# A two-layer hybrid decoder step: no barrier between mixing and feed-forward, three blocks' norm sums inside mixing, and VectorE adding the last block's second tiles

## The chip, the cores and the metric

The kernel runs on the 8 cores of one Trainium2 chip, the same program on each, with different data. Nothing is exchanged between cores. The metric is the device time of the slowest core in microseconds, lower is better.

## The reference

Two layers, each over 2048 prompt tokens of one batch element and 64 sample tokens (16 sequences of 4) per core, D_MODEL 1024:

```python
def _layer(x, attn_fn, h0_re, h0_im, p):
    z = _rmsnorm(x, p['norm1_g']) @ p['w_in']
    q, k, v, u, g = jnp.split(z, [o1, o2, o3, o4], axis=-1)
    q = _rmsnorm(q..., p['q_norm_g']); k = _rmsnorm(k..., p['k_norm_g'])
    attn, k_state, v_state = attn_fn(q, k, v, p['attn_sinks'])     # window of 128 keys
    ssm, h_re, h_im = _s5_branch(u, h0_re, h0_im, p)               # diagonal SSM, GELU, GLU
    g_attn, g_ssm = jnp.split(sigmoid(g + p['b_gate']), 2, axis=-1)
    x = x + (g_attn * (attn @ p['w_attn_o']) + g_ssm * (ssm @ p['w_ssm_o'])) @ p['w_out']
    hdn = relu(_rmsnorm(x, p['norm2_g']) @ p['w_up'])              # 1024 -> 4096
    return x + (hdn * hdn) @ p['w_down'], ...                      # 4096 -> 1024
```

The RMS norm divides each token's column by the root of the mean of its squares. The second norm of a layer, `norm2`, reads the x that mixing has just finished.

## The kernel before, in words

The residual stream stays on chip as `X`, 128 partitions x 8 tiles x 2112 tokens, in float32. Tokens are columns. They are worked in four blocks: blocks 0 to 2 have 512 tokens, block 3 has 576 (512 and the 64 sample tokens), which is cut in two column groups of 256 and 320, since a PSUM bank holds 512 float32 (`subs_of`). Each layer has a mixing part (`block(l, b)` for b = 0 to 3) and a feed-forward part (`ffn(l)`). Each engine has a program of its own, written out by hand in order; semaphores tie them together. Weights come through a ring of six 512 KB buffers (`wr`) that GpSimd's queue refills; a buffer's refill waits for its last matmul.

A mixing block on TensorE (`block` in `pe_program`, L810): the q and k projections with the sums of their norms, v, attention scores and values head by head, among which the previous block's `out` tiles are computed; then 8 tiles `ga` (the attention gate), 8 tiles `ao` (attention output), 4 tiles `u` of the next block, the gate tiles `gs`, four `glu` tiles, and 8 tiles `so` (the SSM output). Six of the eight `gs` tiles (EARLY = 6) stand before `glu`; the last two stand between the `so` tiles. Before `glu` TensorE waits for turns of the GELU output by DMA (32 partitions at a time), UP to UY (`yg_in`), issued by SyncE and GpSimd. In block 3 these have sample parts besides, and so have the turns of u into UP (`turn_u`).

The mix of tile i: VectorE multiplies the gate by the `so` product into `TX` (`a_RSq` in the trace), and GpSimd adds that to `GA` (`mix`, L2022). In block 3 both column groups go this way. GA then feeds `out`, and VectorE adds the product to X (`residual`). In block 3 `out` stands at the very end of mixing.

Each matmul group takes the PSUM bank that `bank_table` gives it, in turn among nb banks, nb = (5, 4, 6, 6) for the four blocks. It waits until the bank's last user is done (`claim`).

A token norm has three steps: ScalarE squares a tile of X into `SQ` (`sq_piece`, L1042), TensorE sums over partitions by a matmul with a constant matrix (`square_sums`, L650), eight tiles to a bank; ScalarE takes logarithm and exponential of the sums for the inverse root (`rs`, L1050 and L1053) into `RS`; VectorE multiplies X by gain and root (`norm`, L1391) into `XN` or, in feed-forward, also `b_XN`.

Between the two parts each engine drains and waits for all five (`fence`, L499). The feed-forward runs 40 units: 8 chunks of 512 hidden columns x 5 column groups (three of 512 tokens, two of 288). TensorE's order is up(0), up(1), dn(0), up(2), dn(1), up(3) and so on: an up unit is 4 groups of 8 matmuls, a down unit 8 groups of 4. ScalarE applies ReLU (L1326), GpSimd squares (L2046), VectorE adds the down product to X. The sums of the second norm are taken here: block 0's before up(0), block 1's after up(0), block 2's after up(1), block 3's after up(2), each followed by root and norm:

```python
for x in range(len(FUNITS) + 1):
    if x < len(FUNITS):
        ...
        if c == 0 and s < 4:
            w.wait_ge(xn_done, 8 * n.up("norms"))
        ...
        if c == 0 and s < 3:
            norm2(s + 1)
```

Of the kernel before, what the change touches and what calls it, by code (L numbers as in the profile page):

```python
# [23 lines left out]
FENCED = 5  # L24
# [84 lines left out]
EARLY = 6  # L109


def mixing_items(l):
# [12 lines left out]
    for b in range(4):  # L125
# [23 lines left out]
        yield from tiles(b, "gs", range(EARLY))  # L149
        yield from tiles(b, "glu", range(4))  # L150
        yield from tiles(b, "so", range(EARLY))
        for i in range(EARLY, 8):
            yield from tiles(b, "gs", [i])
            yield from tiles(b, "so", [i])
# [22 lines left out]
def make_plan():  # L177
# [3 lines left out]
    for l in range(L):  # L181
# [18 lines left out]
        for kind, x, j in ffn_items(l):  # L200
# [4 lines left out]
            for piece in range(8 if kind == "n2" else 1):  # L205
                count += 1
                num[l, 9, kind, x, piece if kind == "n2" else j] = count
# [17 lines left out]
def bank_table():  # L225
# [4 lines left out]
    for b in range(4):  # L230
        nb = (5, 4, 6, 6)[b]
# [25 lines left out]
def build_program():  # L257
# [41 lines left out]
    with stack:  # L299
# [33 lines left out]
        def scope(prefix, shapes):  # L333
# [22 lines left out]
            XN2=([128, 8, 1600], BF16), H0=([128, 4, 512], BF16), H1=([128, 4, 512], BF16), R0=([128, 512], BF16),  # L356
            R1=([128, 512], BF16), BX0=([128, 16, 128], F32), Bi=([128, 2, 256], F32), Ci=([128, 2, 256], F32)))
# [48 lines left out]
        fence_in = sem("fence_in")  # L406
# [31 lines left out]
        up_in2 = sem("up_in2")  # L438
        sqh_done = sem("sqh_done")
# [46 lines left out]
        mix_done = sem("mix_done")  # L486
        res_done = sem("res_done")
# [24 lines left out]
        def sp_program(sp):  # L512
# [23 lines left out]
            def turn_u(b):  # L536
# [5 lines left out]
                for i in range(2):  # L542
                    for d in range(4):
                        sp.dma_start(out=UP[32 * d:32 * d + 32, i::4, 0:128],
                                     in_=u_home(b)[32 * i:32 * i + 32, :, 128 * d:128 * d + 128]).then_inc(up_in, 16)
                        if b == 3:
                            sp.dma_start(out=UP[32 * d:32 * d + 32, i::4, 128:144],
                                         in_=u_home(b)[32 * i:32 * i + 32, :, 512 + 16 * d:528 + 16 * d]).then_inc(up_in, 16)

            for l in range(L):  # L550
# [51 lines left out]
                fence(sp, n)  # L602
# [19 lines left out]
        def pe_program(pe):  # L622
# [87 lines left out]
            def ssm_sample():  # L710
                claim(6)
# [98 lines left out]
            def block(l, b):  # L810
# [75 lines left out]
                for i in range(8):  # L886
# [49 lines left out]
                for i in range(EARLY):  # L936
                    if i % 2 == 0:
                        Wg = weights(8)
                    gate(i)
                Wl = weights(4)  # L940
# [18 lines left out]
                if b == 3:  # L959
                    w.wait_ge(mix_done, n.up("mix", 16))  # L960
# [7 lines left out]
            def ffn(l):  # L968
                Hf = [B["H0"], B["H1"]]

                def x2(blk, k, o, wd):
                    return XNS[0][:, k, 0:512] if blk == 0 else B["XN2"][:, k, o - 512:o - 512 + wd]

                def norm2(blk):
                    for piece in range(8):
                        square_sums(piece, subs_of(blk), [6, 7])

                W = {}
                norm2(0)
                for x in range(len(FUNITS) + 1):  # L980
                    if x < len(FUNITS):
# [6 lines left out]
                        for j in range(4):  # L988
# [3 lines left out]
                            occ[i % 3] = (relu_done, i)  # L992
# [1239 lines left out]
```

## Time and profile before

| | |
|---|---|
| median of 3 runs | 2161.39 us (2159.17 to 2206.15) |
| the profiled execution | 2155.02 us |
| its span on core 3, the slowest | 2153.9 us (cores 2143.3 to 2153.9) |
| TensorE busy in the span | 1849.4 us, 86% |
| VectorE, ScalarE, GpSimd busy | 1165.7, 723.2, 625.4 us |
| granted TensorE clock, mean | 0.930 to 0.936 on the eight cores |

The span runs from the first to the last instruction of a core; the profiled execution takes 1.1 us more. A granted clock of 1.00 is TensorE's full 2.4 GHz, 0.50 is 1.2 GHz; a stretch's mean lies between. Line numbers are those of the kernel before. In the rows, PE is TensorE, DVE VectorE, ACT ScalarE, POOL GpSimd, SP SyncE; "POOLq" and the like are an engine's queue of instructions that count as no work. What stands in brackets behind a row is the engine's idle time before it and who ended it.

### The profile page before, as it was taken

To read this page: it belongs to the slowest core of one execution; us is meant where nothing else is said; L and a number is where in the kernel's file an instruction comes from. 1 tells how busy PE (TensorE), PEld (TensorE's weight loads), DVE (VectorE), ACT (ScalarE), POOL (GpSimd) and SP (SyncE) were. 2 spreads that over 40 slices of the span, in tenths; PEclk is the share of its full clock that TensorE was granted. 3 is DMA by queue.
4 is the path that set the end of the run, shared out by engine and by line. 5 is a ranking of instruction groups with operands and counts; after the bars stand their busy time and mean duration, and the time that the engine had idled before them with its cause. 6 is when DMAs were issued, how large, how long until landed. Compare 5 with 4: busy or idle time off the path is not lost.

```text
span 2153.9 us, 33633 instructions; the slowest of 8 cores (2143.3 to 2153.9 us)
## 1 busy us (share of the span) xinstructions
PE 1849.4 (86%) x10878; PEld 1018.9 (47%) x10878; DVE 1165.7 (54%) x2240; ACT 723.2 (34%) x1226; POOL 625.4 (29%) x857
## 2 busy tenths in 40 slices
PE   4668888878658999999997989897875799999998
PEld 1433444447513555565553444454652255555554
DVE  6474767567324457643454676775653334443444
ACT  6443635353142121113226454534422211111111
POOL 3004141411311353433331232324141133333332
PEclk9589999998978999999997999999997899999999
DMA  9527643443430245544102334334324022222214
GB/s 230 141 56 185 167 118 108 119 107 98 96 79 1 50 82 86 88 79 69 40 23 76 100 117 115 120 109 117 99 79 104 0 40 40 40 40 40 39 21 162
DMA packets 83464, 187.39 MB, mean 87 GB/s; under 512 B 32608, under 2 KB 35808, under 8 KB 83232
## 3 DMA queue, kind: packets, MB, share of 16 engines
q0 software_dynamic: 43568, 143.85, 29.4%
q1 hardware_dynamic: 39728, 41.40, 6.3%
q8 instruction: 94, 1.54, 0.3%
q14 instruction: 74, 0.61, 0.1%
HBM read 214.17 MB, written 36.73 MB: 116 GB/s over the span
## 4 chain that ended last, share of the span: by engine, by line
PE 64%; DVE 15%; ACT 7%; issue 7%; DMA 2%; SPq 2%; POOL 1%; POOLq 1%; DVEq 0%; ACTq 0%
PE PS L640 57%; DVE a_Ma L1388 2%; ACT SQ L1042 1%; DVE b_XN L1391 1%; DVE XN L1391 1%; PE PS L650 1%; DMA a_UY<-a_UP 1%; DVE a_Xc L1597 1%; POOLq L499 1%; DVE a_Mb L1388 1%; DVE a_GA L1388 1%; PE PS L752 1%; PE PS L676 1%; ACT a_Xc L1036 1%; SPq L581 1%
## 5 line engine op out<-in xcount | busy, mean ns | idle before, releaser
L1388 DVE TENSOR_TENSOR X<-X,PS 128x512 f32<-128x512 f32 (+2 forms) x720 | 425.8, 594 | 490.1 <-PE PS L640 477.8
L640 PE MATMUL PS<-XN,wr 128*128 128x512 bf16 (+2 forms) x2512 | 508.4, 357 | 49.4 <-DVE XN L1391 27.7
L640 PE MATMUL PS<-b_H,wr 128*128 128x512 bf16 (+1 forms) x2560 | 486.7, 349 | 24.0 <-DVE X L1388 24.0
L2046 POOL TENSOR_TENSOR b_H<-b_R 128x512 bf16<-128x512 bf16 (+1 forms) x320 | 290.4, 908 | 670.3 <-ACT b_R L1326 662.7
L1326 ACT ACTIVATE b_R<-PS 128x512 bf16<-128x512 f32 (+1 forms) x320 | 167.2, 523 | 771.2 <-PE PS L640 765.5
L640 PEld LDWEIGHTS PS<-XN,wr 128*128 128x128 bf16 x2512 | 245.7, 100 | 276.3 <-issue 76.7
L640 PE MATMUL PS<-b_XN,wr 128*128 128x288 bf16 (+1 forms) x2048 | 362.0, 335 | 14.8 <-DVE b_XN L1391 14.8
L640 PEld LDWEIGHTS PS<-b_H,wr 128*128 128x128 bf16 x2560 | 250.4, 99 | 246.9 <-issue 46.9
L640 PEld LDWEIGHTS PS<-b_XN,wr 128*128 128x128 bf16 x2048 | 201.3, 98 | 166.9 <-issue 20.9
L1964 POOL DMA_DIRECT2D wr<-wab x154 | 82.4, 537 | 501.3 <-PE PS L640 406.1
L640 PE MATMUL PS<-a_GA,wr 128*128 128x512 bf16 (+2 forms) x640 | 130.3, 356 | 4.8 <-POOL a_GA L2026 4.8
L640 PE MATMUL PS<-a_UY,wr 128*128 128x512 bf16 (+2 forms) x352 | 82.6, 389 | 34.6 <-DMA a_UY<-a_UP 22.0
L2026 POOL TENSOR_TENSOR a_GA<-a_GA,a_RSq 128x512 bf16<-128x512 bf16 (+1 forms) x80 | 86.4, 1099 | 68.1 <-DVE a_RSq L1388 66.9
L650 PE MATMUL PS<-SQ,oned 128*128 128x512 bf16 (+2 forms) x160 | 55.2, 391 | 56.4 <-ACT SQ L1042 47.2
L1042 ACT ACTIVATE SQ<-X 128x512 bf16<-128x512 f32 (+1 forms) x128 | 77.1, 634 | 57.3 <-POOLq L499 44.7
L640 PE MATMUL PS<-a_R,wr 128*128 128x256 bf16 (+1 forms) x448 | 80.2, 334 | 10.3 <-DVE a_GA L1388 6.7
L640 PEld LDWEIGHTS PS<-a_GA,wr 128*128 128x128 bf16 x640 | 60.7, 100 | 54.7 <-issue 15.1
L1597 DVE TENSOR_TENSOR_SCAN a_Xc<-MAGT,a_Ma 128x512 bf16<-128x512 f32 x64 | 83.5, 1308 | 3.4 <-DVE a_Ma L1388 0.3
L1185 ACT ACTIVATE a_PT<-PS 128x1024 bf16<-128x1024 f32 x64 | 65.2, 1019 | 49.4 <-PE PS L740 47.3
L1391 DVE SCALAR_TENSOR_TENSOR b_XN<-X,par,RS 128x512 bf16<-128x512 f32 (+1 forms) x48 | 33.4, 767 | 87.2 <-ACT RS L1053 87.2
L1391 DVE SCALAR_TENSOR_TENSOR XN<-X,par,RS 128x512 bf16<-128x512 f32 (+1 forms) x80 | 59.6, 778 | 26.1 <-ACT RS L1053 25.8
L640 PEld LDWEIGHTS PS<-a_UY,wr 128*128 128x128 bf16 x352 | 35.9, 105 | 76.5 <-issue 45.2
(210 smaller groups left out, 1825.1 us busy)
## 6 DMA issues: line engine op xcount, KB each, us to landing
wr<-wab POOLq DMA_DIRECT2D x154, 512.0 KB, 4.2
wr<-wf POOLq DMA_DIRECT2D x64, 512.0 KB, 7.0
wr<-wa POOLq DMA_DIRECT2D x22, 512.0 KB, 11.6
wab<-wr SPq DMA_DIRECT2D x22, 512.0 KB, 12.6
wab<-wa POOLq DMA_DIRECT2D x22, 512.0 KB, 6.0
yt<-X SPq DMA_DIRECT2D x3, 2048.0 KB, 7.8
X<-xt SPq DMA_DIRECT2D x2, 2048.0 KB, 32.5
X<-xt SPq DMA_DIRECT2D x1, 2304.0 KB, 20.5
```

What stands on the lines that cost most here:

```text
L499: e.drain().then_inc(fence_in, 1)
L640: mm = pe.matmul(out, lhsT=lh, rhs=rh, start=(i == 0), stop=(i == m))
L650: mm = pe.matmul(PSUM[:, bank, 0:wd], lhsT=oned[:, :], rhs=SQ[piece % 2][:, o:o + wd], start=(piece == 0), stop=(piece == 7))
L1042: act.activation(out=SQ[piece % 2][:, 0:wd], in_=X[:, piece, c0:c0 + wd], func=AF.Square).then_inc(sq_done, 1)
L1185: act.activation(out=PT[:, h % 2, 0:1024], in_=PSUM[:, 2:4, :].rearrange("p a c -> p (a c)"), func=AF.Exp).then_inc(exp_done, 1)
L1326: act.activation(out=B["R%d" % (j % 2)][:, 0:wd], in_=PSUM[:, i % 3, 0:wd], func=AF.Relu).then_inc(relu_done, 1)
L1388: return dve.tensor_tensor(out=out, in0=a, in1=b, op=o)
L1391: return dve.scalar_tensor_tensor(out=out, in0=a, scalar=s, in1=b, op0=o0, op1=o1)
L1597: dve.tensor_tensor_scan(out=Xg[:, c, :], data0=mt, data1=Ma[:, c, :], initial=0.0, op0=ALU.mult, op1=ALU.add).then_inc(g_done, 1)
L1964: pool.dma_start(out=WR[li % RING][:, :], in_=src).then_inc(w_in[li % RING], 16)
L2026: pool.tensor_tensor(out=GA[:, i, o:o + wd], in0=GA[:, i, o:o + wd], in1=TX[x % 2][:, 0:wd], op=ALU.add).then_inc(mix_done, 1)
L2046: pool.tensor_tensor(out=B["H%d" % (x % 2)][:, j, 0:wd], in0=R[:, 0:wd], in1=R[:, 0:wd], op=ALU.mult).then_inc(hf_done, 1)
```

## The change

1. The fence goes. Each engine walks from mixing into feed-forward by its ordinary semaphores. SyncE waits for the last `out` product before it loads the next layer's tables.
2. The squares and sums of the second norm move: block 0's into the `ga` phase of mixing block 2 (bank 5), block 1's into that of block 3 (bank 5), block 2's among the `gs` tiles of block 3 (bank 7, `LATE_SUMS`), block 3's into up(0) (two pieces behind each of its four groups). Block 0's root is taken at the start of block 3, the roots of blocks 1 and 2 at its end, into buffers of their own (`RS1`, `RS2`).
3. VectorE norms tile i of block 0 right behind the residual of tile i of block 3's `out`; blocks 1 and 2 follow, block 3's norm stands behind the down products of unit 0.
4. In block 3 all eight `gs` tiles stand before `glu` (`early(3)` = 8); banks nb = (5, 4, 5, 5).
5. In block 3 GpSimd adds the first column group only; VectorE adds the second (320 columns) itself, one tile late (`mix_second`).
6. Block 3's turn of u: SyncE and GpSimd issue the eight main parts first and the eight sample parts behind them, with a semaphore of their own; TensorE waits for the main parts only.

```diff
-EARLY = 6
+def early(b):
+    return 8 if b == 3 else 6
+LATE_SUMS = ((), (0,), (1,), (2,), (3,), (4,), (5,), (6, 7))
...
-            if b < 2:
-                yield (b + 2, "ss", i, 0)
+            yield (b + 2, "ss", i, 0) if b < 2 else (9, "n2", b - 2, i)
...
-        nb = (5, 4, 6, 6)[b]
+        nb = (5, 4, 5, 5)[b]
...
-                fence(sp, n)
+                w.wait_ge(mm_done, NUM[l, 3, "out", 7, 1])
...
+                    else:
+                        square_sums(i, subs_of(b - 2), [5])
...
-                for i in range(EARLY):
+                for i in range(early(b)):
                     if i % 2 == 0:
                         Wg = weights(8)
                     gate(i)
+                    if b == 3:
+                        for piece in LATE_SUMS[i]:
+                            square_sums(piece, subs_of(2), [7])
...
-                    w.wait_ge(mix_done, n.up("mix", 16))
+                    w.wait_ge(mix_done, n.up("mix", 8))
+                    w.wait_ge(mixd_done, 8 * (l + 1))
...
-                norm2(0)
...
+                            if x == 0:
+                                for piece in (2 * j, 2 * j + 1):
+                                    square_sums(piece, subs_of(3), [6, 7])
...
-                        if c == 0 and s < 3:
-                            norm2(s + 1)
...
-                fence(pe, n)
-                occ.clear()
...
-            def rs(num7, subs, banks):
+            def rs(num7, subs, banks, dst=RS, after=None):
...
+            def sq_final(l, blk, piece):
+                w.wait_ge(res_done, 40 * l + (8 * (blk + 1) if blk < 3 else 26 + 2 * piece))
+                sq_piece(NUM[l, 9, "n2", blk, piece], blk, piece)
...
-                if b < 3 and not first:
+                if b == 3:
+                    rs(NUM[l, 9, "n2", 0, 7], subs_of(0), [5])
+                elif not first:
                     rs(NUM[l, b + 1, "ss", 7, 0], subs_of(b + 1), sum_banks(b + 1))
...
+                if b == 3:
+                    w.wait_ge(yg_done, 5 + 17 * l + 12)
+                    rs(NUM[l, 9, "n2", 1, 7], subs_of(1), [5], RSN[1], 0)
+                    rs(NUM[l, 9, "n2", 2, 7], subs_of(2), [7], RSN[2], 0)
...
+                def mix_second(i):
+                    o, wd = subs[1]
+                    w.wait_ge(mixs_done, 40 * l + 26 + 2 * i)
+                    tt(GA[:, i, o:o + wd], GA[:, i, o:o + wd], SG[i % 2][:, 0:wd], ALU.add).then_inc(mixd_done, 1)
...
+                        if si == 1 and i > 0:
+                            mix_second(i - 1)
...
+                    mix_second(7)
+                    w.wait_ge(hs_out, 16 * (l + 1))
                     for i in range(8):
                         residual(3, i)
+                        norm2(l, 0, [i])
...
-                norm2(0)
-                norm2(1)
+                norm2(l, 1)
+                norm2(l, 2)
                 for x, (c, s) in enumerate(FUNITS):
                     blk, o, wd = FSUBS[s]
-                    if c == 0 and s < 2:
-                        norm2(s + 2)
+                    if x == 1:
+                        norm2(l, 3)
```

TensorE at the seam of layer 0, first before, then after. `a_GA` is the mixed input of `out`, `SQ,oned` a sum of squares, `XN` and `b_XN` the normed x that `up` reads, `b_H` the hidden activations that `down` reads:

```order
L640 MATMUL PS<-a_GA,wr 128x256 x8
L640 MATMUL PS<-a_GA,wr 128x320 x8
L650 MATMUL PS<-SQ,oned 128x512 x8
L640 MATMUL PS<-XN,wr 128x512 x32
L650 MATMUL PS<-SQ,oned 128x512 x8
L640 MATMUL PS<-b_XN,wr 128x512 x32
```

```order
L653 MATMUL PS<-a_GA,wr 128x256 x8
L653 MATMUL PS<-a_GA,wr 128x320 x8
L653 MATMUL PS<-XN,wr 128x512 x8
L663 MATMUL PS<-SQ,oned 128x256
L663 MATMUL PS<-SQ,oned 128x320
```

The sums between `out` and up(0), and between up(0) and up(1), are gone; those of block 3 stand inside up(0), twice behind each group.

VectorE in the last mixing block of layer 0, first before, then after, two tiles of the mix and one tile of `out`. `a_RSq<-a_PT,PS` is gate times `so`, `a_GA<-a_GA,a_RSq` the add, `X<-X,PS` the residual, `XN<-X,par,RS` a norm tile:

```order
L1388 TENSOR_TENSOR a_RSq<-a_PT,PS 128x256
L1388 TENSOR_TENSOR a_RSq<-a_PT,PS 128x320
...
L1388 TENSOR_TENSOR X<-X,PS 128x256
L1388 TENSOR_TENSOR X<-X,PS 128x320
L1391 SCALAR_TENSOR_TENSOR XN<-X,par,RS 128x512 x8
```

```order
L1417 TENSOR_TENSOR a_RSq<-a_PT,PS 128x256
L1417 TENSOR_TENSOR a_GA<-a_GA,a_RSq 128x320
L1417 TENSOR_TENSOR a_RSq<-a_PT,PS 128x320
...
L1417 TENSOR_TENSOR X<-X,PS 128x256
L1417 TENSOR_TENSOR X<-X,PS 128x320
L1420 SCALAR_TENSOR_TENSOR XN<-X,par,RS 128x512
```

The second add, GpSimd's before, stands between the two products of the next tile, and the eight norm tiles of block 0 stand one by one behind the residuals.

## Rows read from the trace of the kernel before

**Rows 1.** Spans and mean granted TensorE clock by core

```profile
core 3: 2153.9 us, clock 0.932
```

**Rows 2.** Busy time of stretches, feed-forward; columns: PE, PEld, DVE, ACT, POOL, PEclk, DMA share, GB/s

```profile
720.00:1150.00 430.00, 420.69 (x2354) 231.12 (x2353) 220.43 (x392) 104.48 (x188) 160.73 (x200) 0.98 0.36 66
...
1760.00:2153.00 393.00, 387.75 (x2184) 211.65 (x2182) 166.25 (x280) 69.59 (x134) 130.36 (x157) 1.00 0.23 53
```

**Rows 3.** The same view: both openings of feed-forward, both ends of mixing

```profile
589.80:695.20 105.40, 69.87 (x266) 27.82 (x266) 37.77 (x56) 33.50 (x60) 16.17 (x18) 0.77 0.17 41
1628.40:1736.10 107.70, 67.74 (x266) 27.28 (x266) 37.86 (x56) 33.28 (x59) 16.17 (x18) 0.79 0.13 29
529.20:574.00 44.80, 30.73 (x231) 22.31 (x228) 17.76 (x56) 12.21 (x26) 22.47 (x37) 0.89 0.29 78
1571.60:1612.60 41.00, 29.64 (x232) 22.37 (x229) 17.84 (x56) 12.11 (x26) 22.48 (x37) 0.92 0.31 84
```

**Rows 4.** Who waited for whom from 590 to 696 us: total, times, longest

```profile
DVE b_XN L1391 <- ACT RS L1053: 43.4, 3, 15.1
...
ACT SQ L1042 <- POOLq L499: 21.8, 1, 21.8
```

**Rows 5.** TensorE in order of time, opening of feed-forward in layer 0

```profile
573.99 15.84 PE L640 MATMUL PS<-a_GA,wr 128*128 128x256 bf16 x128 [2.38 <-POOL a_GA L2026]
...
684.37 4.08 PE L640 MATMUL PS<-b_XN,wr 128*128 128x288 bf16 x32
688.29 7.07 PE L640 MATMUL PS<-b_H,wr 128*128 128x512 bf16 x32
695.20 4.08 PE L640 MATMUL PS<-b_XN,wr 128*128 128x288 bf16 x32
```

**Rows 6.** VectorE in order of time: a product, residuals, and two norms

```profile
555.02 0.29 DVE L1388 TENSOR_TENSOR a_R<-a_UY,a_RSq 128x256 bf16<-128x256 bf16 x1 [0.46 <-ACT a_RSq L1289]
...
588.85 0.42 DVE L1388 TENSOR_TENSOR X<-X,PS 128x256 f32<-128x256 f32 x1 [0.39 <-PE PS L640]
589.94 0.49 DVE L1388 TENSOR_TENSOR X<-X,PS 128x320 f32<-128x320 f32 x1 [0.67 <-PE PS L640]
602.65 5.39 DVE L1391 SCALAR_TENSOR_TENSOR XN<-X,par,RS 128x512 bf16<-128x512 f32 x8 [12.23 <-ACT RS L1053]
...
670.95 5.92 DVE L1391 SCALAR_TENSOR_TENSOR b_XN<-X,par,RS 128x576 bf16<-128x576 f32 x8 [13.25 <-ACT RS L1053]
```

**Rows 7.** TensorE in order of time, last mixing block: gs, glu, so

```profile
529.20 6.04 PE L640 MATMUL PS<-XN,wr 128*128 128x256 bf16 x48
...
551.36 6.48 PE L640 MATMUL PS<-a_UY,wr 128*128 128x256 bf16 x32 [9.86 <-DMA a_UY<-a_UP]
559.44 6.07 PE L640 MATMUL PS<-a_R,wr 128*128 128x256 bf16 x48 [1.61 <-DVE a_R L1388]
```

**Rows 8.** ScalarE in order of time: gate sigmoids, squares of block 1

```profile
534.85 3.35 ACT L1278 ACTIVATE a_PT<-PS,par 128x256 bf16<-128x256 f32 x8
...
602.46 1.13 ACT L1042 ACTIVATE SQ<-X 128x512 bf16<-128x512 f32 x2
```

**Rows 9.** GpSimd in order of time: adds of block 2 and of block 3

```profile
423.15 4.47 POOL L2026 TENSOR_TENSOR a_GA<-a_GA,a_RSq 128x512 bf16<-128x512 bf16 x4
...
560.79 3.56 POOL L2026 TENSOR_TENSOR a_GA<-a_GA,a_RSq 128x256 bf16<-128x256 bf16 x5 [17.42 <-DVE a_RSq L1388]
```

**Rows 10.** VectorE in order of time: a product with GpSimd idle, and with it adding

```profile
375.00 0.69 DVE L1388 TENSOR_TENSOR a_Ma<-a_Xc,PH 128x1024 bf16<-128x1024 bf16 x1
...
424.41 0.69 DVE L1388 TENSOR_TENSOR a_RSq<-a_PT,PS 128x512 bf16<-128x512 bf16 x1 [3.94 <-POOL a_GA L2026]
...
426.12 2.06 DVE L1388 TENSOR_TENSOR a_Ma<-a_Xc,PH 128x1024 bf16<-128x1024 bf16 x1
```

**Rows 11.** TensorE in order of time, u tiles in block 2

```profile
395.40 2.12 PE L640 MATMUL PS<-XN,wr 128*128 128x256 bf16 x16 [1.84 <-DVE a_GA L1388]
```

**Rows 12.** ScalarE in order of time, start of block 3

```profile
438.92 1.28 ACT L1141 ACT_TABLE_LOAD   x1
```

More of the change, by code:

```diff
@@ L23 @@
 TWO_PI = 2.0 * math.pi
-FENCED = 5
 RING = 6
@@ L148, in mixing_items @@
             yield from tiles(b + 1, "u", range(4))
-        yield from tiles(b, "gs", range(EARLY))
+        for i in range(early(b)):
+            yield from tiles(b, "gs", [i])
+            if b == 3:
+                for piece in LATE_SUMS[i]:
+                    yield (9, "n2", 2, piece)
         yield from tiles(b, "glu", range(4))
-        yield from tiles(b, "so", range(EARLY))
-        for i in range(EARLY, 8):
+        yield from tiles(b, "so", range(early(b)))
+        for i in range(early(b), 8):
             yield from tiles(b, "gs", [i])
@@ L204, in make_plan @@
                 continue
-            for piece in range(8 if kind == "n2" else 1):
-                count += 1
-                num[l, 9, kind, x, piece if kind == "n2" else j] = count
+            count += 1
+            num[l, 9, kind, x, j] = count
             if kind != "n2":
@@ L381, in build_program, with gate_home @@
         xc_flat = [Xc[i][:, :, :].rearrange("p a b -> p (a b)") for i in range(2)]
+        GS2 = [xn_flat[0][:, 2048 + 576 * i:2624 + 576 * i] for i in range(2)]
         GS1 = {b: [xc_flat[1][:, 0:512], xc_flat[1][:, 512:1024]] if b < 3 else xc_flat for b in range(4)}
+        def gate_home(b, i):
+            return GS0[i] if i < 4 else GS1[b][i - 4] if i < 6 else GS2[i - 6]
         H0b = Mb[:, 0, :].rearrange("p (c n) -> p c n", c=2)
@@ L934, in branch @@
                         dense((b, "so", i, si), [(cols(Ws, i, k, 4), rhs[k]) for k in range(4)], wd, "mixs", mixs_done)
-                for i in range(EARLY):
+                for i in range(early(b)):
                     if i % 2 == 0:
@@ L971, in x2 @@
                 def x2(blk, k, o, wd):
[L972 to L976, printed above, removed]
+                    if blk in (0, 3):
+                        return XNS[blk // 3][:, k, o - 512 * blk:o - 512 * blk + wd]
+                    return B["XN2"][:, k, o - 512:o - 512 + wd]
                 W = {}
-                norm2(0)
                 for x in range(len(FUNITS) + 1):
@@ L1241, in block @@
                         sq_piece(NUM[l, b + 2, "ss", i, 0], b + 2, i)
+                    else:
+                        sq_final(l, b - 2, i)
                     for si, (o, wd) in enumerate(subs):
@@ L1277, in block @@
                         w.wait_ge(mm_done, num("gs", i, si))
-                        act.activation(out=(GS0[i] if i < 4 else GS1[b][i - 4])[:, o:o + wd], in_=PSUM[:, BANK[b, "gs", i, si], 0:wd], func=AF.Sigmoid,
+                        act.activation(out=gate_home(b, i)[:, o:o + wd], in_=PSUM[:, BANK[b, "gs", i, si], 0:wd], func=AF.Sigmoid,
                                        bias=p_col(P_BG, l, 16, 8 + i)).then_inc(gs_out, 1)
@@ L1293, in block @@
                 base = n.at("gs")
-                for i in range(EARLY, 8):
+                for i in range(early(b), 8):
                     for si, (o, wd) in enumerate(subs):
@@ L1346, in ffn @@
                             rs(NUM[l + 1, 0, "ss", 7, 0], subs_of(0), sum_banks(0))
-                    if c == 0 and s < 3:
-                        squares(s + 1, range(2, 8))
-                        rs(NUM[l, 9, "n2", s + 1, 7], subs_of(s + 1), [6, 7])
+                    if x == 0:
+                        rs(NUM[l, 9, "n2", 3, 7], subs_of(3), [6, 7], RSN[3], n.at("norms") - 2)
             tables_first(0)
@@ L1391, in stt, with norm @@
                 return dve.scalar_tensor_tensor(out=out, in0=a, scalar=s, in1=b, op0=o0, op1=o1)
-            def norm(dst, blk, gcol, tiles=range(8)):
+            def norm(dst, blk, gcol, tiles=range(8), root=RS):
                 c0, wd = 512 * blk, width_of(blk)
@@ L2022, in mix @@
                 def mix(i):
-                    for o, wd in subs_of(b):
-                        x = n.up("mix")
-                        w.wait_ge(mixs_done, x)
-                        pool.tensor_tensor(out=GA[:, i, o:o + wd], in0=GA[:, i, o:o + wd], in1=TX[x % 2][:, 0:wd], op=ALU.add).then_inc(mix_done, 1)
+                    o, wd = subs_of(b)[0]
+                    x = n.up("mix", ns)
+                    T = TX[i % 2]
+                    w.wait_ge(mixs_done, x - ns + 1)
+                    pool.tensor_tensor(out=GA[:, i, o:o + wd], in0=GA[:, i, o:o + wd], in1=T[:, 0:wd], op=ALU.add).then_inc(mix_done, 1)
                 for i in range(8):
```

106 lines of the change are left out of this document (62 added, 44 removed).

## The prediction

> **What bounds the kernel now.** I read the cores first: all run alike, core 3 ends last [rows 1], so one core's trace stands for all. Then busy time by stretch. In the long feed-forward stretches TensorE is busy 420.7 of 430 us and 387.8 of 393 us at a granted clock of 0.98 and 1.00 [rows 2]: nothing but fewer matmuls would shorten them. At each opening of feed-forward it is otherwise. From the end of `out` to the start of up(4), 105.4 us in layer 0 and 107.7 us in layer 1, TensorE is busy 69.9 and 67.7 us, at a clock of 0.77 and 0.79 [rows 3]. The list of waits says why: VectorE waited 43.4 us in three waits for the roots of ScalarE, and ScalarE 21.8 us, across `out` and the barrier, before its first square could start [rows 4]. Each of the four norms is a chain of squares, sums, root and eight VectorE tiles, with TensorE cold or idle beside it. The two ends of mixing, from the first `gs` tile to the first `out` group, take 44.8 and 41.0 us with some 30 us of TensorE work [rows 3].
>
> **The opening of feed-forward, after.** Until up(4) starts, TensorE must do six units of 512 tokens (up 0 to 2, down 0 to 2) and one of 288. At full clock a 512 unit takes 695.20 - 688.29 = 6.91 us, the 288 unit 688.29 - 684.37 = 3.92 us [rows 5]; together 41.5 + 3.9 = 45.4 us. Block 3's sums add 16 matmuls of 256 or 320 columns, by `out`'s 15.84 us for 128 such [rows 5] 2.0 us. Ahead of up(0) stands the tail of `out`: the last residual, 0.49 us, and block 0's last norm tile, 5.39 / 8 = 0.67 us [rows 6], with handovers 1.4 us. VectorE keeps up during `out`: 0.42 + 0.49 + 0.67 = 1.58 us a tile [rows 6] against 15.84 / 8 = 1.98 us of TensorE [rows 5]. Sum 48.8 us.
>
> Does anything else hold TensorE there? ScalarE needs per up group of 1.73 us two squares (1.13 us for a pair of 512 columns [rows 8], some 1.3 for 576) and a ReLU of 0.6; TensorE takes 1.73 + 0.5 us, so they are level and the cost is 0 to 3 us over up(0); I take 0. The norms of blocks 1 and 2 take 5.39 us each [rows 6]: done 5.4 and 10.8 us after block 0's, where up(1) starts at about 8.9 and up(2) at 22.7 us. Block 3's norm, 5.92 us [rows 6], follows unit 0's down products at 23.5 us, ends at 29.4 us, and up(3) starts at 36.5 us. So 48.8 us against 105.4 and 107.7: **-56.6 and -58.9, together -115.5 us**. The drain and the wait for it are within this.
>
> **The end of the last mixing block.** Two `gs` tiles, 2.01 us each (48 matmuls, three tiles, 6.04 us), move from between the `so` tiles to ahead of `glu`, where TensorE stood 9.86 us for the DMAs in layer 0 [rows 7]. But block 2's sums now stand among them, and the first waits for ScalarE's square, which is queued behind the sigmoids of gates 0 and 1. ScalarE begins those at 534.85 [rows 8], so the first sum runs at about 536.4; TensorE is done with gates 0 and 1 at 533.2. From the first gate to `glu`: 8 x 2.01 = 16.1, sums 8 x 0.22 = 1.8, wait 3.1, a colder clock behind it 1.0; 22.0 us. In layer 0 that is the 22.2 us that the DMAs took to arrive anyway (551.36 - 529.20). `glu` and its tail, 559.44 - 551.36 = 8.1 us at a low clock [rows 7], come behind a busy TensorE and should take 5.7. The `so` tiles take 6.07 / 6 = 1.0 us each [rows 7].
>
> Then the adds. Before, GpSimd made 16 at 3.56 / 5 = 0.71 us [rows 9], and everybody waited for it: `out` began 573.99 - 559.44 = 14.6 us after `so` [rows 5, 7]. Now it makes eight, and VectorE per tile two products of 0.42 and 0.49 us (the form of the residuals, PSUM and SBUF in) and an add of two SBUF operands. That add the trace does not show; the same form with 256 columns took 0.29 us [rows 6] when GpSimd was idle. Against it: a VectorE operation with both inputs in SBUF took 2.06 us while GpSimd added, 0.69 us when it didn't, and one with a PSUM input took 0.69 us beside it [rows 9, 10]. So such an add waits while GpSimd works. VectorE finishes the first product and can begin its add at once, before GpSimd hears of the product by semaphore; if it wins each time, a tile costs 0.33 us more and the stage about 1.05 x 8 + 1.4 = 9.8 us; if it loses each time, 0.7 us more again, 15.4 us. I take 9.8, nearest to the idle row.
>
> The Trainium skill, SBUF — State Buffer, section Who interferes with whom, says that a VectorE instruction with two SBUF inputs and a GpSimd instruction that reads SBUF exclude each other, and that the order of issue decides. By that rule the whole sum rests on who issues first, between the two figures above, which the trace's rows agree with.
>
> From first gate to `out`: 22.0 + 5.7 + 9.8 = 37.5 us against 44.8 and 41.0 [rows 3]: **-7.3 and -3.5, together -10.8 us** (from +1 to -14).
>
> **What it costs.** In block 2, 8 sums of 0.22 us enter the `ga` phase. A little later TensorE waits on VectorE (1.84 us at 395.40 for a bank of the mix [rows 11]), so part is hidden, but a GELU sigmoid behind `ga` 4 comes 1.1 us later. One bank fewer makes the u tiles wait for one mix tile more, about 1.3 us, which postpones the DMA chain that follows. In block 3 the same sums, about 1.1 us. Together 3.4 us a layer, bounds 0 and 6: **+6.8**. In return ScalarE takes the root of block 0 at the start of block 3, where it idles, and loads the logarithm's table with it; before, that load of 1.28 us stood on the path behind the last GpSimd add [rows 12]. With one bank order more favourable: **-3.0** (0 to -4). Block 3's turn of u in two parts lets TensorE go on sooner by up to 1.7 us, but VectorE then waits 3.94 us for GpSimd, whose adds stand behind its 16 issues as before [rows 10]: 0.
>
> The SyncE wait in place of the barrier has only the next layer's tables and two cache copies behind it; nobody needs them before unit 3. The ring's refills keep their distance: up(0)'s two weights are issued when the last add is done, 16 us before they are read.
>
> **Sum.** 2155.0 - 115.5 - 10.8 + 6.8 - 3.0 = 2032.5 us against the profiled execution's 2155.02. The median of the runs is 6.4 us above that execution, so in terms of the median 2161.4 - 122.5 = **2038.9 us**.
>
> **The rivals.** (a) The forecast, everything in place: 2039, its own range 2022 to 2055. (b) VectorE and GpSimd block each other at each tile: `so` to `out` takes 15.4 us instead of 9.8, and with the bank and sum costs at their upper ends: 2039 + 11 + 5 = 2055 us. For it the 2.06 us row; against it the order of issue. (c) The waits move instead of going: TensorE in up(0) to up(3) waits for squares, late norms or weights, at the low clock, some 20 us a layer: 2079 us. For it, ScalarE and TensorE are level in up(0), and a run of short pauses keeps the clock low, as the 0.77 shows [rows 3]; against it, the margins of 3.5 to 12 us above. (d) Slower: the pauses at the openings are what lets TensorE have the full clock later, and without them the granted clock of the feed-forward falls. The two long stretches hold 808 us of busy TensorE [rows 2]; a mean clock of 0.87 in them adds 808 x (1 / 0.87 - 1) = 121 us and eats the gain, and at 0.85 the kernel is slower, 2039 + 143 = 2182 us. Against it: the last 393 us of the kernel run without a pause to speak of at 1.00 [rows 2].
>
> The Trainium skill, TensorE: Matmul & The Clock Gate, Part 1, states a limit on peak current: with three or more cores of a die in dense matmuls the whole die runs at 13/16 of the full clock. By that rule the feed-forward would run at 0.81 and cost some 190 us more; the trace, dense on eight cores at 1.00, doesn't agree.
>
> (e) The change doesn't do what it says, since the norm of block 0 still ends only with the last residual: only the first of four norm chains would stay, as 1.4 us; this is in the sum.
>
> **How the numbers follow.** (a) 0.74, (b) 0.12, (c) 0.10, (d) 0.02, and 0.02 for something better than (a). The time is (a)'s. The range reaches down to 2020 for costs that are all hidden, and up to 2068, past (b) and half way to (c). Within 2% means 2118 to 2205 us, about what a measurement of this kernel tells from no change; only a much worse (c) or a mild (d) lies there: 0.02. Slower 0.02, faster 0.96.
>
> **What would show it.** Right: TensorE's stretch from the end of `out` to up(4) is 48 to 53 us, with clock near 1.00; the residuals of block 3 alternate with norm tiles; first gate to `out` is 36 to 40 us; no ScalarE table load behind the last add at the start of block 3. Wrong: waits of TensorE for `XN` or `SQ` of over 2 us in up(0) to up(3), VectorE's adds at about 1 us instead of 0.33, mixing blocks 2 and 3 longer by over 6 us a layer, or a granted clock under 0.95 in the long stretches.

## The result, and the profile after

| | before | after |
|---|---|---|
| median of the runs (6 of each, side by side) | 2167.82 us | 2041.18 us |
| ratio to before, 95% interval | | 0.9426 [0.9403, 0.9449] |
| profiled execution | 2155.02 us | 2037.39 us |
| TensorE busy share of the span | 86% | 89% |

The forecast was 2038.9 us. In some executions of either kernel one die's cores show a lower mean granted clock (0.84 to 0.93 in two of the six after) and take longer; they are in the medians, while the ratios, here and below, compare only the others. The cores after run as alike as before [rows 1]; core 6 is the slowest, and its mean clock rose from 0.936 to 0.954. Cores of the changed kernel (span and mean granted clock):

```profile
core 6: 2036.2 us, clock 0.954
core 7: 2029.9 us, clock 0.954
```

First the stretches that answer to [rows 3] and [rows 2]: the opening of feed-forward in layer 0 from the end of `out` to up(4), the end of mixing ahead of it, and the two long stretches. Changed kernel, core 6, busy time by stretch (stretch, length, then PE, PEld, DVE, ACT, POOL, PEclk, DMA share, GB/s):

```profile
535.00:573.00 38.00, 31.06 (x237) 23.25 (x238) 18.63 (x63) 20.05 (x39) 16.86 (x30) 0.96 0.33 86
588.80:638.80 50.00, 47.06 (x237) 23.46 (x242) 40.94 (x49) 13.61 (x27) 18.18 (x17) 1.00 0.35 84
650.00:1085.00 435.00, 423.68 (x2365) 235.02 (x2398) 226.67 (x411) 104.99 (x189) 166.29 (x206) 0.99 0.35 65
1640.00:2036.00 396.00, 388.34 (x2162) 212.78 (x2193) 166.19 (x280) 70.19 (x135) 132.30 (x158) 1.00 0.24 53
```

The opening shrank from 105.4 to 50.0 us, and TensorE is busy 47.1 of them at 1.00, where before it was busy 69.9 at 0.77. So 33 us of idle time went, and 23 us of busy time. Of those 23, about 5 are the 24 sums of blocks 0 to 2, which are now done in mixing (24 x 0.22 us, an estimate from the 0.22 us of one sum at full clock); the rest, some 18 us, was the low clock. The long stretches kept their clock.

TensorE in order of time from the first `gs` tile to up(4), changed kernel, core 6 (start, duration, operation, idle time before it):

```profile
535.03 4.08 PE L653 MATMUL PS<-XN,wr 128*128 128x256 bf16 x32
...
542.38 3.35 PE L653 MATMUL PS<-XN,wr 128*128 128x256 bf16 x16 [3.27 <-ACT SQ L1059]
...
557.32 4.08 PE L653 MATMUL PS<-a_UY,wr 128*128 128x256 bf16 x32
...
563.19 8.00 PE L653 MATMUL PS<-a_R,wr 128*128 128x256 bf16 x64 [1.79 <-DVE a_R L1417]
...
572.97 15.84 PE L653 MATMUL PS<-a_GA,wr 128*128 128x256 bf16 x128 [1.78 <-DVE a_GA L1417]
590.53 1.67 PE L653 MATMUL PS<-XN,wr 128*128 128x512 bf16 x7 [1.72 <-DVE XN L1420]
...
623.66 4.48 PE L653 MATMUL PS<-b_H,wr 128*128 128x512 bf16 x20 [1.00 <-DVE X L1417]
...
638.80 4.08 PE L653 MATMUL PS<-XN,wr 128*128 128x288 bf16 x32
```

`glu` follows the first `gs` after 22.29 us, `so` after 5.87 more, `out` after 9.78 more. The 9.86 us that `glu` waited for a DMA [rows 7] are filled with `gs` tiles, and a wait of 3.27 us for ScalarE's square has come instead. Between `out` and up(0) lie 1.72 us.

VectorE around that seam, same kernel and core:

```profile
588.91 0.49 DVE L1417 TENSOR_TENSOR X<-X,PS 128x320 f32<-128x320 f32 x1 [0.48 <-PE PS L653]
589.32 0.74 DVE L1420 SCALAR_TENSOR_TENSOR XN<-X,par,RS 128x512 bf16<-128x512 f32 x1
589.98 15.46 DVE L1420 SCALAR_TENSOR_TENSOR b_XN<-X,par,b_RS 128x512 bf16<-128x512 f32 x16
...
613.87 9.05 DVE L1420 SCALAR_TENSOR_TENSOR XN<-X,par,RS 128x576 bf16<-128x576 f32 x8
```

The last residual is followed at once by block 0's last norm tile and by those of blocks 1 and 2: no chain is left. But the sixteen tiles take 0.97 us each, the eight of block 3 1.13 us, against 0.67 and 0.74 in [rows 6].

Where all of it went, averaged over the eight cores from TensorE's timelines (us, layer 0 / layer 1):

| stretch | before | after |
|---|---|---|
| v of block 2 to v of block 3 | 118.7 / 118.6 | 118.2 / 117.4 |
| v of block 3 to the sample matmuls | 76.4 / 77.2 | 78.3 / 78.7 |
| first `gs` to `glu` | 21.3 / 18.7 | 22.3 / 21.3 |
| `glu` to `so` | 8.0 / 7.6 | 5.9 / 5.9 |
| `so` to `out` | 14.6 / 14.3 | 9.8 / 9.5 |
| start of `out` through up(4) | 125.3 / 125.6 | 69.8 / 69.8 |

Before rounding they add up to -119.8 us. The mean span of the eight cores fell by 118.3 us (that of the slowest core by 117.7), so some 1.5 us were lost in stretches that are not listed. The same table of two further runs of the changed kernel (the controls below) agrees to 0.2 us in the last four rows, but the first row of layer 0 came out at 119.6 and 119.5: below about 1.5 us that row decides nothing. "The table" below means these stretches.

### The profile page after: what moved, and what is told of

It reads as the page before. It is cut to its first block, busy times and chain, and to the rows that moved or that the text cites. A ratio compares the mean times of both kernels' runs of the same rounds, so it can differ in the third digit from the quotient of the medians.

```text
span 2036.2 us, 33442 instructions; the slowest of 8 cores (2027.5 to 2036.2 us)
## 1 busy us (share of the span) xinstructions
PE 1802.7 (89%) x10717; PEld 1015.1 (50%) x10878; DVE 1183.1 (58%) x2256; ACT 720.8 (35%) x1226; POOL 619.0 (30%) x841
## 4 chain that ended last, share of the span: by engine, by line
PE 71%; DVE 11%; issue 7%; ACT 6%; POOL 2%; DMA 2%; SPq 1%; DVEq 0%; ACTq 0%; POOLq 0%
PE PS L653 63%; DVE a_Ma L1417 1%; PE PS L663 1%; PE PS L767 1%; PE PS L689 1%; DVE a_GA L1417 1%; ACT a_Xc L1053 1%; DVE a_R L1417 1%; DVE XN L1420 1%; ACT a_RSq L1220 1%; DMA a_UP<-a_R 1%; ACT a_RSq L1219 1%; DVE a_Mb L1417 1%; DVE a_Xc L1629 1%; DVE H L1417 1%
## 5 line engine op out<-in xcount | busy, mean ns | idle before, releaser
L653 PE MATMUL PS<-XN,wr 128*128 128x512 bf16 (+3 forms) x3485 | 636.6, 336 | 42.9 <-DVE XN L1420 14.7
L653 PEld LDWEIGHTS PS<-XN,wr 128*128 128x128 bf16 x3536 | 347.7, 99 | 288.3 <-issue 52.6
L653 PE MATMUL PS<-b_H,wr 128*128 128x512 bf16 (+1 forms) x2514 | 467.6, 342 | 10.4 <-DVE X L1417 7.8
L653 PE MATMUL PS<-b_XN,wr 128*128 128x512 bf16 x1006 | 223.5, 379 | 0.9
L653 PEld LDWEIGHTS PS<-b_XN,wr 128*128 128x128 bf16 x1024 | 100.2, 98 | 117.2
L2078 POOL TENSOR_TENSOR a_GA<-a_GA,a_RSq 128x512 bf16<-128x512 bf16 (+1 forms) x64 | 74.1, 1171 | 63.6 <-DVE a_RSq L1417 59.8
L653 PE MATMUL PS<-a_R,wr 128*128 128x512 bf16 (+2 forms) x443 | 77.5, 328 | 13.4 <-DVE a_GA L1417 9.4
L653 PEld LDWEIGHTS PS<-a_GA,wr 128*128 128x128 bf16 x640 | 60.9, 101 | 53.6 <-issue 14.3
L1209 ACT ACTIVATE a_PT<-PS 128x1024 bf16<-128x1024 f32 x64 | 65.2, 1019 | 49.2 <-PE PS L755 47.1
L1420 DVE SCALAR_TENSOR_TENSOR XN<-X,par,RS 128x512 bf16<-128x512 f32 (+1 forms) x96 | 78.8, 848 | 0.3 <-DVE TS L1417 0.2
L1417 DVE TENSOR_TENSOR a_PT<-a_PT,EB 128x1024 bf16<-128x1024 bf16 x64 | 43.8, 688 | 51.9 <-ACT a_PT L1209 51.1
L767 PE MATMUL PS<-a_PT,a_VTO 128*128 128x256 bf16 x192 | 38.8, 321 | 36.0 <-DVE a_R L1417 20.9
## 6 DMA issues: line engine op xcount, KB each, us to landing
wr<-wa POOLq DMA_DIRECT2D x22, 512.0 KB, 10.8
```

Source lines behind the costliest of these rows:

```text
L653: mm = pe.matmul(out, lhsT=lh, rhs=rh, start=(i == 0), stop=(i == m))
L767: pe.matmul(out[:, 128 * t:128 * t + 256], lhsT=VTO[:, 1 + t, hp_, :], rhs=Pt[:, t, :], start=(t == 0), stop=False)
L1209: act.activation(out=PT[:, h % 2, 0:1024], in_=PSUM[:, 2:4, :].rearrange("p a c -> p (a c)"), func=AF.Exp).then_inc(exp_done, 1)
L1417: return dve.tensor_tensor(out=out, in0=a, in1=b, op=o)
L1420: return dve.scalar_tensor_tensor(out=out, in0=a, scalar=s, in1=b, op0=o0, op1=o1)
L2078: pool.tensor_tensor(out=GA[:, i, o:o + wd], in0=GA[:, i, o:o + wd], in1=T[:, 0:wd], op=ALU.add).then_inc(mix_done, 1)
```

## The experiments

The kernels were run in three groups, each on a chip of its own: the first holds the barrier's two kernels and the adds, the second the six gates, ScalarE's order and the kernel without GpSimd's reads, the third the sums, the sixth bank and the late samples. All but one start from the changed kernel. Ratios are to the kernel before on the same chip.

**The changed kernel again.**

> The changed kernel once more, as the common measure of these four runs: 0.943 of the kernel before, 2036 to 2042 us.

> The changed kernel as the measure of these four runs: 0.943 of the kernel before. From the first gs tile of the last mixing block to glu 20.6 to 22.3 us, glu to so 5.9, so to out 9.8 and 9.5 us.

Measured: 0.9433 [0.9403, 0.9462] in the first group and 0.9471 [0.9419, 0.9522] in the second, the latter from two executions only. The kernels below are read against the ratio of their group. The third group has no such run: its kernels are read against the 0.9426 above and, above all, by the table.

**The barrier alone put back.**

```diff
+        def fence(e, n):
+            e.drain().then_inc(fence_in, 1)
+            e.wait_ge(fence_in, 5 * n.up("fence"))
...
+                fence(pe, n)      # and the same on the other four engines
                 ffn(l)
```

> The changed kernel with the barrier between mixing and feed-forward put back, the norm sums left inside mixing. Theory A (the norm chains cost the time, the barrier little): the roots are ready, so the barrier costs the drains and GpSimd's wait for its weights in flight, 3 to 6 us a layer: 6 to 12 us more than the changed kernel, about 2048. Rival B (the barrier itself cost most of the 120 us, since it let nobody work ahead): 50 us or more come back, 2090 or above.

Measured: 0.9525 [0.9498, 0.9553], 0.0092 above its control, some 20 us, where 6 to 12 were expected; the stretch from `out` through up(4) grew by 8.1 and 8.9 us. In order of time, core 3 of this kernel, first TensorE, then GpSimd, VectorE and ScalarE:

```profile
594.26 3.57 PE L660 MATMUL PS<-XN,wr 128*128 128x512 bf16 x8 [6.38 <-POOLq L516]
...
594.26:597.83 3.57, 3.57 (x9) 1.28 (x10) 3.57 (x7) 0.69 (x2) 1.00 (x2) 0.50 0.50 75
```

```profile
598.67 8.62 POOL L2108 TENSOR_TENSOR b_H<-b_R 128x512 bf16<-128x512 bf16 x3 [3.42 <-ACT b_R L1362]
```

```profile
593.71 10.69 DVE L1429 SCALAR_TENSOR_TENSOR b_XN<-X,par,b_RS 128x512 bf16<-128x512 f32 x16 [4.58 <-POOLq L516]
```

```profile
605.39 0.60 ACT L1362 ACTIVATE b_R<-PS 128x512 bf16<-128x512 f32 x1 [2.45 <-POOL b_H L2108]
```

up(0) waited 6.38 us instead of 1.72. That is the barrier's own price, 4.7 us. The rest came behind it: TensorE took 3.57 us for its first eight matmuls instead of 1.9, at a granted clock of 0.50 (the second of its lines is the busy time of just that stretch), and GpSimd's first three squares took 8.62 us while VectorE ran its sixteen norm tiles back to back in 10.69 us. ScalarE then waited 2.45 us for a buffer. So the barrier costs nearly twice its wait. It still leaves 84% of the gain (0.0475 of 0.0567): the barrier was not what held the kernel before.

**The barrier alone taken out of the kernel before.**

```diff
-                fence(sp, n)
+                w.wait_ge(mm_done, NUM[l, 3, "out", 7, 1])
...
-                fence(pe, n)
-                occ.clear()
...
+                        w.wait_ge(res_done, 40 * l + (8 * (blk + 1) if blk < 3 else 40))
```

> The kernel before with its barrier taken out (semaphore waits in its place where data needs them) and nothing else changed: the sums of the second norm stay in feed-forward. Theory A: block 0's squares start during the out tiles, its sums follow at once, up(0) starts some 6 us sooner a layer: 8 to 16 us less than before, about 2150. Rival B: without the barrier most of the gain is had, 2110 or less.

Measured: 0.996 [0.9937, 0.9984], 8.6 us. TensorE at the opening, core 6 of this kernel:

```profile
591.84 0.89 PE L650 MATMUL PS<-SQ,oned 128*128 128x512 bf16 x2 [0.66 <-ACT SQ L1040]
...
603.72 8.78 PE L640 MATMUL PS<-XN,wr 128*128 128x512 bf16 x32 [8.49 <-DVE XN L1389]
```

The sums start sooner, but up(0) waits 8.49 us for the norm and runs at 0.27 us a matmul. With the four chains in place the barrier's removal is worth 5 to 6 us a layer of 56: the moved norms are the change, the fence a small part of it, which is worth 8 to 9 us a layer once they are moved.

**GpSimd makes both adds of block 3 again.**

```diff
-                    w.wait_ge(mix_done, n.up("mix", 8))
-                    w.wait_ge(mixd_done, 8 * (l + 1))
+                    w.wait_ge(mix_done, n.up("mix", 16))
...
-                        if si == 1 and i > 0:
-                            mix_second(i - 1)
```

> The changed kernel with GpSimd adding both column groups of the last mixing block again (16 adds of 0.7 us). Theory A: the adds end the stage, 16 x 0.71 + about 1.5 us = 13 us from the first so tile to out instead of 9.8: 3 us a layer, 6 us more. Rival C (TensorE ends that stage, or VectorE and GpSimd block each other and the move wins nothing): 0 to 1 us, out begins 9.8 us after so as in the changed kernel.

Measured: 0.9509 [0.9485, 0.9533], some 16 us above its control. TensorE, its granted clock (the last figure but two) at the start of `out`, and GpSimd, core 7 of this kernel:

```profile
561.61 6.28 PE L653 MATMUL PS<-a_R,wr 128*128 128x256 bf16 x48 [1.79 <-DVE a_R L1416]
...
575.79 18.73 PE L653 MATMUL PS<-a_GA,wr 128*128 128x256 bf16 x128 [4.87 <-POOL a_GA L2071]
```

```profile
575.79:581.79 6.00, 6.00 (x27) 3.89 (x28) 1.75 (x4) 0.68 (x1) 1.23 (x3) 0.51 0.77 141
```

```profile
562.95 7.50 POOL L2071 TENSOR_TENSOR a_GA<-a_GA,a_RSq 128x256 bf16<-128x256 bf16 x10 [10.71 <-DVE a_RSq L1416]
```

`so` to `out` takes 14.2 us, close to what [rows 5, 7] showed before. That is 4.4 and 4.7 us, and a term that the expectation had not priced comes with it: after 4.87 us of idling `out` itself takes 18.73 us instead of 15.84, its first 6 us at a granted clock of 0.51. In the table the stretch that contains it is 2.3 and 2.5 us longer. Direction as expected, size more than double: a wait ahead of a dense stretch is paid twice.

**Six gates ahead of `glu` again.**

```diff
-    return 8 if b == 3 else 6
+    return 6
...
-LATE_SUMS = ((), (0,), (1,), (2,), (3,), (4,), (5,), (6, 7))
+LATE_SUMS = ((), (0,), (1,), (2,), (3, 4), (5, 6, 7), (), ())
```

> The changed kernel with six gs tiles ahead of glu and two between the so tiles, as before, block 2's sums spread over the six. Theory A (TensorE's work bounds both parts): glu begins 4 us sooner, the so stage is 4 us longer, the sum stays within 1 us a layer. Rival D (glu then waits for the DMAs, as it did for 9.9 us): 3 to 5 us a layer are lost, 6 to 10 us in all.

Measured: 0.9452 [0.9432, 0.9472], not to be told from its control. First `gs` to `glu` 19.4 / 19.5 us (2.8 and 1.6 less), `so` to `out` 13.4 in both layers (3.6 and 3.9 more), `glu` to `so` 0.8 more in layer 1. TensorE, core 5 of this kernel:

```profile
549.46 4.08 PE L653 MATMUL PS<-a_UY,wr 128*128 128x256 bf16 x32
...
568.72 15.84 PE L653 MATMUL PS<-a_GA,wr 128*128 128x256 bf16 x128 [1.47 <-DVE a_GA L1421]
```

Together 0.8 us more in layer 0, as expected, and 3.1 more in layer 1, where at most 1 was. Two tiles of 2 us cost about 2 x 2 us wherever they stand. The move of the gates gives 1 to 3 us a layer and no more, and the time of the whole kernel does not show it.

**The squares of block 2 no longer queue behind a GELU piece.** In the changed kernel ScalarE runs the sigmoid of the GELU's last piece ahead of gates 0 and 1, and only then the first square. Changed kernel, core 6:

```profile
540.18 0.42 ACT L1259 ACTIVATE a_T<-a_T 128x256 bf16<-128x256 bf16 x1 [4.49 <-DVE a_T L1417]
540.50 0.88 ACT L1307 ACTIVATE a_PT<-PS,par 128x256 bf16<-128x256 f32 x2
541.27 0.63 ACT L1059 ACTIVATE SQ<-X 128x512 bf16<-128x512 f32 x1
```

ScalarE idles 4.49 us for VectorE's GELU operand, with finished gates waiting; this is the other end of TensorE's 3.27 us. The edit puts two gates and a square ahead of it:

```diff
-                    gelu(256)
...
+                    if b == 3 and i == 2:
+                        gelu(256)
```

> The changed kernel with ScalarE working the sigmoids of gates 0 and 1 and the first square of block 2 ahead of the sample tokens' GELU sigmoid instead of behind it. Theory A (TensorE's 3.27 us wait for the first square is on the path): the wait goes, 3 to 4 us a layer less, about 7 us in all, 2030. Rival D (the DMAs of UP to UY end the stage anyway): first gate to glu stays above 20 us, gain under 2 us; also, if the GELU sigmoid comes later by this, the DMAs do too, and it gets slower.

Measured: 0.9391 [0.9376, 0.9406], median 2028.87 us. Core 1 of this kernel, ScalarE, then TensorE:

```profile
533.34 0.62 ACT L1059 ACTIVATE SQ<-X 128x512 bf16<-128x512 f32 x1
...
535.85 0.42 ACT L1259 ACTIVATE a_T<-a_T 128x256 bf16<-128x256 bf16 x1 [0.45 <-DVE a_T L1418]
```

```profile
530.69 4.08 PE L653 MATMUL PS<-XN,wr 128*128 128x256 bf16 x32
535.01 2.12 PE L653 MATMUL PS<-XN,wr 128*128 128x256 bf16 x16
...
548.28 4.08 PE L653 MATMUL PS<-a_UY,wr 128*128 128x256 bf16 x32
```

The wait is gone, gate 2 runs at full clock (2.12 us instead of 3.35), and first `gs` to `glu` falls from 22.3 / 21.3 to 17.6 / 18.7 us, 7 us for both layers, as expected. Run later, that piece of the GELU costs nothing: `glu` to `out` stayed as it was. So in the changed kernel those 22 us were set by ScalarE's queue, not by the DMA.

**GpSimd reads nothing while VectorE norms.** Here the squares of units 0 to 2 are left out, and a constant is written in their place.

```diff
+                        if x < 3:
+                            pool.memset(B["H%d" % (x % 2)][:, j, 0:wd], 0.5).then_inc(hf_done, 1)
```

> The changed kernel where GpSimd in units 0, 1 and 2 of each feed-forward writes a constant into the hidden tile instead of squaring (it leaves out the squares of these units, so GpSimd reads nothing from SBUF there). Theory E (VectorE's norm tiles and GpSimd's squares exclude each other): the 16 norm tiles of blocks 1 and 2 take 10.7 us in place of 15.5, the 8 of block 3 5.9 in place of 9.05, GpSimd's own operations their bare length, and TensorE's 1.0 us wait in down unit 1 goes: 1 to 3 us less in all. Rival F (the norm tiles are slow for another reason, the new root buffers or X being read by ScalarE too): 15.5 and 9.05 stay.

Measured: 0.9406 [0.9386, 0.9426], which the intervals do not tell from the changed kernel (0.9471 in this group, 0.9426 above); the stretches do. VectorE, core 4 of this kernel:

```profile
587.41 10.68 DVE L1420 SCALAR_TENSOR_TENSOR b_XN<-X,par,b_RS 128x512 bf16<-128x512 f32 x16
...
611.45 5.91 DVE L1420 SCALAR_TENSOR_TENSOR XN<-X,par,RS 128x576 bf16<-128x576 f32 x8
```

The norms are back at the 0.67 and 0.74 us a tile of [rows 6], TensorE's wait of 1.00 us ahead of its `b_H` matmuls is gone, and the stretch through up(4) is 1.2 us shorter in both layers. The rows of the changed kernel on the other side, GpSimd on core 6:

```profile
599.74 1.59 POOL L2098 TENSOR_TENSOR b_H<-b_R 128x512 bf16<-128x512 bf16 x1 [1.17 <-ACT b_R L1354]
...
607.14 1.04 POOL L2098 TENSOR_TENSOR b_H<-b_R 128x512 bf16<-128x512 bf16 x1 [0.69 <-ACT b_R L1354]
```

A square beside a norm took up to 1.59 us; the one at 607.14, behind the last norm tile, took 1.04. The two engines slow each other, and that is shown.

**The sums of blocks 0 and 1 left out of mixing, then a sixth bank as well.** The first leaves out these squares and sums and forms both roots from a leftover tile, so that the time of root and norm stays. The second differs from it in one line:

```diff
-            yield (b + 2, "ss", i, 0) if b < 2 else (9, "n2", b - 2, i)
+            if b < 2:
+                yield (b + 2, "ss", i, 0)
...
-        nb = (5, 4, 5, 5)[b]
+        nb = (5, 4, 6, 6)[b]      # in the second kernel alone
```

> The changed kernel without block 0's and block 1's squares and sums in the ga phases of mixing blocks 2 and 3 (it leaves this part out; both roots are formed from a leftover tile, so the time of root and norm stays). Theory A (these sums cost TensorE time that is partly hidden behind VectorE): about 1 us a block less than the changed kernel, 2 to 5 us in all; v of block 2 to v of block 3 about 117.5, v of block 3 to the sample matmuls 77 instead of 78.5. Rival G (hidden wholly): no difference in either stretch.

> The kernel of the run before in this set with six PSUM banks in turn in blocks 2 and 3 as in the kernel before, in place of five. Theory A (one bank fewer makes the u tiles of block 2 wait for one mix tile more): 1.3 us a layer less than with five banks, in v of block 2 to v of block 3. Rival G (a bank order that starts block 3's second unit sooner pays for it): no difference or up to 2 us slower with six.

Measured: 0.9418 [0.9399, 0.9436] and 0.9414 [0.9389, 0.9439]; the ratios tell neither from the changed kernel. In the table, leaving out the sums takes 1.1 and 0.9 us off block 3 and nothing off block 2 (its layer 1 even came out 1.8 us longer, which stays unexplained). The sixth bank then takes 2.1 / 1.6 us off block 2 and 0.3 / 1.3 off block 3. Both together against the mean of the three runs of the changed kernel: 3.7 us in layer 0 and 1.9 in layer 1. The bank's 1.6 us in layer 1 only undo the 1.8 that the kernel with five banks had come out longer, and in block 2 differences below 1.5 us say nothing, so of the bank alone layer 0's 2.1 us is the one reading.

**GpSimd's eight sample issues moved behind its first four adds**, on top of the edit of ScalarE's order:

```diff
+                    if b == 2 and i == 3:
+                        turn_sample()
```

> Sigmoids first as in the earlier run, and besides GpSimd issues the eight sample parts of block 3's turn of u behind mix tile 3 instead of ahead of mix tile 0. Theory H (VectorE waits 3.9 us in block 2 for GpSimd's first adds, which stand behind these issues, and block 3 starts when the adds are done): 2 to 4 us a layer less, 2021 to 2025 us. Rival I (the same issues then stand before adds 4 to 7 and hold those up as long): 0 to 1 us, as sigmoids first alone, 0.939 of the kernel before.

Measured: 0.9377 [0.9357, 0.9398], median 2026.21 us, the lowest of the study. GpSimd, core 3 of this kernel:

```profile
421.69 4.95 POOL L2081 TENSOR_TENSOR a_GA<-a_GA,a_RSq 128x512 bf16<-128x512 bf16 x4 [0.92 <-DVE a_RSq L1418]
426.58 4.37 POOL L2034 DMA_DIRECT2D a_UP<-a_R  x8
```

The adds now stand first, but the issues, 4.37 us for eight, stand ahead of the next ones: the stretch to v of block 3 is 0.9 us shorter in layer 0 and the same in layer 1. Against the kernel with only ScalarE's order changed the intervals overlap, and the two ran on different chips; a gain from this part, of which 2 to 4 us a layer were expected, is not shown.

## Why the prediction was right, step by step

The time came out 2.3 us above the forecast, and its mechanism was the one named: four norm chains off the path, the low clock with them. The nearness is in part luck: the profiled executions differ by 117.6 us where the sum had 122.5, and the 6.4 us that the forecast added, to go from the profiled execution to the median, were 3.8 after.

- **The openings, -115.5.** Measured on the eight cores -55.6 and -55.8, together -111.4. One step was mis-sized. "The norms of blocks 1 and 2 take 5.39 us each: done 5.4 and 10.8 us after block 0's" was taken from [rows 6], where GpSimd stood idle. In its new place the norm runs beside GpSimd's squares and took 15.46 us, block 3's 9.05 instead of 5.92. The margins held most of it; the rest is TensorE's 1.00 us, and without GpSimd's reads the opening is 1.2 us shorter, all of the difference between 50.0 and the 48.8 of the forecast, 2.4 us for both layers. For the adds the working had reckoned with just this exclusion, for the norms it had not. The other 2 us of the term are cores: 105.4 and 107.7 were core 3's, some 2 us more in all than the mean of the eight.
- **The wait for the squares in up(0), priced 0 to 3.** 0: the sums follow each group without a wait.
- **The end of mixing, -10.8.** -5.8 and -4.1, together -9.9. On core 6, layer 0, 37.9 us stand against the 37.5 forecast, term by term 22.3 (22.0), 5.9 (5.7), 9.8 (9.8). The wait for the first square is 3.27 us (3.1). But the working put the 3.1 down to two gates in ScalarE's queue; the trace shows ScalarE idle for 4.49 us in front of a GELU piece, and reordering it paid 7 us. The kernel before had the same wait, just ahead of the gates at 534.85 that the working read [rows 8]. ScalarE there, core 3:

```profile
534.53 0.42 ACT L1235 ACTIVATE a_T<-a_T 128x256 bf16<-128x256 bf16 x1 [4.50 <-DVE a_T L1388]
```

  So the size was right, since it came from a start time in the trace, and its cause was not read.
- **The adds.** VectorE won the order of issue, as taken: 0.32 us for its add (0.33 forecast) and 9.8 us for the stage; rival (b), 15.4 us, fell. The 1.05 us a tile in the working does not follow from its own three VectorE operations (0.42 + 0.49 + 0.33 = 1.24 us). The trace shows TensorE's eight `so` tiles in 8.00 us without a wait, 1.00 us each, and `out` 1.78 us behind them: TensorE set the stage's pace, and VectorE kept up. VectorE and GpSimd in the mix, core 6 of the changed kernel:

```profile
567.55 0.32 DVE L1417 TENSOR_TENSOR a_GA<-a_GA,a_RSq 128x320 bf16<-128x320 bf16 x1
```

```profile
567.78 0.67 POOL L2078 TENSOR_TENSOR a_GA<-a_GA,a_RSq 128x256 bf16<-128x256 bf16 x1 [0.63 <-DVE a_RSq L1417]
```

- **The costs, +6.8, and their return, -3.0.** Net +3.8 forecast, +1.6 measured in the table, +2.5 with the mean of the three runs of the changed kernel. Without sums and with six banks 5.6 us of that mean come back, so the cost was near its forecast of 6.8, in block 3 in both layers (1.5 and 2.2 us), in block 2 of layer 1 not at all. What is left, about -3, is put down to the return by subtraction; no run takes the return alone away. What the traces show is that the load of the table moved. Changed kernel, core 6, ScalarE at the start of block 3:

```profile
435.21 1.28 ACT L1067 ACT_TABLE_LOAD   x1
...
444.55 0.38 ACT L1165 ACTIVATE a_RSq<-PS 128x256 f32<-128x256 f32 x1 [0.84 <-POOL a_GA L2078]
```

  The table load of [rows 12] now stands 9 us ahead of the end of the last add, and the logarithm follows that add without one.
- **The rivals.** (c), waits moved into up(0) to up(3), fell except for 1.00 us. (d), a clock that falls once the pauses are gone, fell: in the profiled execution the granted clock is 0.99 and 1.00 in the long stretches, on all eight cores at once. The limit of the Trainium skill, TensorE: Matmul & The Clock Gate, Part 1, by which dense matmuls on three or more cores of a die run at 13/16 of the full clock, would have made them nearly a quarter longer (an estimate from 16/13); these stretches do not bear it out. (e) was in the sum and came as 1.72 us.

## What to carry to other kernels

A norm between two dense stretches costs its chain and then the clock: move its squares, sums and roots to where the engines have room, and leave only the last tile's norm behind the last residual. When an instruction moves, price it by the company it gets in its new place, not by a row from where it stood alone. And if an engine waits, read what it has in its queue behind the wait: reordering one ScalarE piece gave 7 us, with no work taken away.

## What the runs showed of the hardware

- VectorE's norm (float32 and bf16 from SBUF, `scalar_tensor_tensor`) and GpSimd's square slow each other: 0.67 us a norm tile when GpSimd reads nothing or is held up, 0.97 beside it. This is the exclusion of the Trainium skill, SBUF — State Buffer, section Who interferes with whom, and the trace agrees. Who loses is not settled. Behind the barrier VectorE ran sixteen tiles in 10.69 us, and GpSimd's first square took 6.62 us of the 8.62 of its first three, ending 0.9 us after the last tile; so it went on six of the eight cores in layer 0, while on the other two the engines took turns. Without the barrier GpSimd's squares took 1.0 to 1.6 us each, and VectorE's sixteen 15.46. In both cases VectorE had begun its tiles some 3 to 5 us before the first square, so the order in which the two series began does not explain the difference; its cause is open.
- An idle time is paid again at the restart: after 4.87 us without work 128 matmuls took 18.73 us, their first 6 us at a granted clock of 0.51; after 1.78 us they took 15.84. The barrier's 4.7 us of waiting became 8 to 9.
